# The hidden row of a second-kind layer: three products of 256 columns for each tile and half, in place of one of 512 and one of 256

## What was changed

The wide product is cut in two products of 256 columns, which go into the same columns 0 to 255 as the short one. Nothing is left in columns 256 to 511, so no engine has to add the two parts. Per tile and half the products are now lo x hi, hi x hi and hi x lo, in this order.

The squared ReLU is made straight from the bank by two engines: ScalarE writes relu(a) to `relu2` (with an ACTIVATE in place of a COPY, reading columns 0 to 255), VectorE multiplies a, from the bank, by `relu2` into `sum2` and raises `acc_free`. The separate pass of VectorE over `sum2` and the semaphore `hid_ready` are gone; `hidden_hi` waits for `acc_free` instead.

```diff
@@ hidden, TensorE
                     for kt in kts:
                         for n in range(2):
-                            o, cols = a[n], slice(n * P, (n + 1) * P)
-                            if kt:
-                                pe.matmul(o[:, 0:SEQ], lo[:, kt, cols], hT_hi[:, kt, :], start=False, stop=False)
-                            mm = pe.matmul(o[:, :], hi[:, kt, cols], hT[:, :, kt, :], start=kt == 0, stop=kt == KT - 1)
-                            if not kt:
-                                pe.matmul(o[:, 0:SEQ], lo[:, kt, cols], hT_hi[:, kt, :], start=False, stop=False)
+                            o, cols = a[n][:, 0:SEQ], slice(n * P, (n + 1) * P)
+                            pe.matmul(o, lo[:, kt, cols], hT_hi[:, kt, :], start=kt == 0, stop=False)
+                            pe.matmul(o, hi[:, kt, cols], hT_hi[:, kt, :], start=False, stop=False)
+                            mm = pe.matmul(o, hi[:, kt, cols], hT_lo[:, kt, :], start=False, stop=kt == KT - 1)
@@ ScalarE
-                def cross():
+                def positive():
                     used(1)
                     a = block_of()
                     for n in range(2):
-                        ins = act.copy(cross2[:, n, :], a[n][:, SEQ:2 * SEQ])
-                    ins.then_inc(cross_ready, 1)
+                        ins = act.activation(relu2[:, n, :], a[n][:, 0:SEQ], ACT.Relu)
+                    ins.then_inc(relu_ready, 1)
 
                 def hidden_hi(at, j):
-                    act.wait_ge(hid_ready, q.next("hid"))
+                    q.next("hid")
+                    read_out(q.now("blk"))
                     act.copy(hid2T_hi[:, bass.ds(at, 2), :], sum2[j % 2][:, :, :]).then_inc(hid_hi, 1)
...
-                        cross()
+                        positive()
@@ VectorE
-                    dve.wait_ge(cross_ready, q.next("hid"))
+                    dve.wait_ge(relu_ready, q.next("hid"))
                     for n in range(2):
-                        ins = dve.tensor_tensor(sum2[j % 2][:, n, :], a[n][:, 0:SEQ], cross2[:, n, :], ALU.add)
+                        ins = dve.tensor_tensor(sum2[j % 2][:, n, :], a[n][:, 0:SEQ], relu2[:, n, :], ALU.mult)
                     ins.then_inc(acc_free, 1)
-                    dve.wait_ge(acc_free, q.now("blk") + 2)
-                    dve.scalar_tensor_tensor(sum2[j % 2][:, :, :], sum2[j % 2][:, :, :], 0.0, sum2[j % 2][:, :, :],
-                                             ALU.max, ALU.mult).then_inc(hid_ready, 1)
```

More of the change, by code:

```diff
@@ L290, in build @@
         sum2 = [over("sum2", [P, 2, SEQ], 64)]
-        cross2 = over("cross2", [P, 2, SEQ], 66)
+        relu2 = over("relu2", [P, 2, SEQ], 66)
         grows = cst[0:G_W, C_ROWS:C_ROWS + P]
@@ L361, in build @@
         bgate_in = [sem(f"bgate_in{i}") for i in range(2)]
-        cross_ready = sem("cross_ready")
-        hid_ready = sem("hid_ready")
+        relu_ready = sem("relu_ready")
         hid_hi = sem("hid_hi")
```

## The computation

```python
D_FF_2 = 4 * D_MODEL            # 4096

def hybrid_layer(x, ...):
    ...
    hf = rms_norm_2(x, g_ffn)
    x = x + jnp.square(jax.nn.relu(hf @ w_up)) @ w_down
    return x
```

## Where the time went without the edit

| | |
|---|---|
| median of the runs | 1439.38 us |
| the profiled execution: first to last instruction | 1437.9 us |
| TensorE products busy | 1426.8 us, 7017 products |
| weight loads busy | 1186.0 us |
| VectorE busy | 941.6 us |
| ScalarE busy | 746.9 us |
| products of the hidden rows | L1048 x512, L1047 x448, L1050 x64 |
| all DMA | 257.11 MB, 179 GB/s on average |

### One profiled run, no edit

One profiled execution on the slowest core, in us unless ns is written; L12 is line 12 of the kernel. 1 busy time (PEld: TensorE's weight loads), 2 busy tenths in 40 slices (PEclk: granted clock), 3 DMA queues, 4 the chain that ended last, 5 costly groups with the idle time before them and its releaser, 6 DMA issues.

```text
span 1437.9 us, 19037 instructions
## 1 busy us (share of the span) xinstructions
PE 1426.8 (99%) x7017; PEld 1186.0 (82%) x7017; DVE 941.6 (65%) x1167; ACT 746.9 (52%) x998; POOL 100.8 (7%) x117
## 2 busy tenths in 40 slices
PE   9999999999999999999999999999999999999997
PEld 7788888888788888888888888888888888888886
DVE  6766655446757555446799878764467998787642
ACT  7665544345855444336665445544266654455431
POOL 1211000002111000000220000000002200000001
PEclk9999999999999999999999999999999999999999
DMA  9533755455434755465355566555553555665550
GB/s 337 175 120 116 234 180 198 166 188 167 154 118 151 229 175 183 168 205 187 129 181 176 185 206 208 199 180 200 175 187 126 182 176 184 206 207 200 181 186 29
DMA packets 172582, 257.11 MB, mean 179 GB/s; under 512 B 8518, under 2 KB 90323, under 8 KB 172384
## 3 DMA queue, kind: packets, MB, share of 16 engines
q1 hardware_dynamic: 169152, 248.84, 52.0%
q10 hardware_dynamic: 3168, 6.73, 1.4%
q0 software_dynamic: 192, 0.59, 0.1%
HBM read 255.08 MB, written 1.05 MB: 178 GB/s over the span
## 4 chain that ended last, share of the span: by engine, by line
PE 95%; POOL 1%; DVE 1%; issue 1%; ACT 1%; DMA 0%; ACTq 0%; POOLq 0%; DVEq 0%
PE bank L523 24%; PE bank L525 23%; PE bank L524 23%; PE bank L1048 8%; PE bank L569 4%; PE bank L1047 4%; PE bank L552 1%; PE bank L554 1%; PE bank L553 1%; PE bank L714 1%; POOL cst L2347 1%; PE bank L905 1%; PE bank L671 1%; PE bank L697 1%; PE bank L1050 1%
## 5 line engine op out<-in xcount | busy, mean ns | idle before, releaser
L1654 DVE TENSOR_TENSOR w_lo<-w_raw,w_hi 128x2048 fp32r<-128x2048 f32 (+1 forms) x246 | 536.2, 2184 | 214.7 <-ACT w_hi L1112 211.9
L1112 ACT CAST w_hi<-w_raw 128x2048 fp32r<-128x2048 f32 (+1 forms) x246 | 446.7, 1824 | 232.0 <-PE bank L525 207.5
L523 PE MATMUL bank<-w_hi,hT 128*128 128x512 f32 (+1 forms) x1056 | 418.4, 396 | 0.0
L525 PE MATMUL bank<-w_hi,hT 128*128 128x512 f32 (+1 forms) x1056 | 411.3, 389 | 0.0
L524 PE MATMUL bank<-w_lo,hT 128*128 128x512 f32 (+1 forms) x1056 | 410.7, 389 | 0.0
L525 PEld LDWEIGHTS bank<-w_hi,hT 128*128 128x128 f32 x1056 | 198.6, 188 | 41.4
L523 PEld LDWEIGHTS bank<-w_hi,hT 128*128 128x128 f32 x1056 | 198.8, 188 | 40.2 <-issue 2.3
L524 PEld LDWEIGHTS bank<-w_lo,hT 128*128 128x128 f32 x1056 | 199.0, 188 | 38.1
L1048 PE MATMUL bank<-hT,w_hi 128*128 128x512 f32 x512 | 178.3, 396 | 0.2
L1047 PE MATMUL bank<-hT,w_lo 128*128 128x256 f32 x448 | 125.1, 279 | 0.0
L2288 POOL TENSOR_TENSOR stat<-stat,cst 128x2 f32<-128x2 f32 (+4 forms) x24 | 44.8, 1869 | 960.1 <-DVE stat L1703 831.5
(11 more groups left out here) (271 smaller groups left out, 1603.0 us busy)
## 6 DMA issues: line engine op xcount, KB each, us to landing
w_raw<-in_w_gate SPq DMA_DIRECT2D x108, 512.0 KB, 3.9
w_raw<-in_w_up SPq DMA_DIRECT2D x108, 512.0 KB, 4.5
w_raw<-in_w_down SPq DMA_DIRECT2D x104, 512.0 KB, 4.4
w_raw<-in_w_in SPq DMA_DIRECT2D x86, 512.0 KB, 4.6
w_raw<-in_w_out SPq DMA_DIRECT2D x16, 512.0 KB, 4.2
w_raw<-in_w_branch SPq DMA_DIRECT2D x32, 256.0 KB, 2.8
w_raw<-in_w_o SPq DMA_DIRECT2D x16, 512.0 KB, 4.3
bgate<-in_b_gate ACTq DMA_DIRECT2D x16, 256.0 KB, 3.3
```

Of the source, the lines that this page charges most:

```text
L523: pe.matmul(o, hi[:, kt, rows_of(r)], w_hi[:, s, j, 0:cols], start=begin, stop=False)
L525: mm = pe.matmul(o, lo[:, kt, rows_of(r)], w_hi[:, s, j, 0:cols], start=False, stop=end)
L1112: act.copy(w_hi[:, s, 0:kts, :], w_raw[:, s, 0:kts, :]).then_inc(hi_ready, 1)
L1654: dve.tensor_tensor(w_lo[:, s, 0:kts, :], w_raw[:, s, 0:kts, :], w_hi[:, s, 0:kts, :].bitcast(F32), ALU.subtract).then_inc(lo_ready, 1)
```

## Timing with the edit

Change in run time: +0.33%.

The kernel after takes 1444.28 us, median of five runs (1443.34 to 1445.29), beside 1438.61 us for the kernel before, median of five (1438.42 to 1440.01). The medians lie 5.7 us apart. The ratio of the runs is 1.0033 with a 95% interval of 1.0022 to 1.0045, which is 3.2 to 6.5 us: by the bound of 0.2% a small but real loss. The profiled execution spans 1443.5 us, 5.6 us more than before.

A forecast was written before the change was run, and what follows sets the result against it. TensorE was taken to bound the kernel. Products +0.6, instructions 0, emptying 0 and exposed chain +0.2 us made 1439.38 + 0.8 = 1440.2 us, with a range of 1434.3 to 1445.5 us.

The forecast's parts named there:

- second rival: Hidden-stage products: a fixed cost rides on each product and its load, 0.12 us a step; 1444.8 us, chance 0.25.
- What bounds the kernel: Both changed stages: TensorE bounds them, busy 99% of the span; VectorE and ScalarE hide under it but for two places.
- Part 1: Hidden-stage products: 512 pairs become triples of 0.351 us, 0.0012 us more each, costing 0.6 us; the deciding term.
- s: Distance of starts in an unbroken run of 256-column products, taken as 0.117 us; each 0.001 us is 1.54 us of time.
- Lower bounds: Start distance of 256-column products: 0.112 us from weight loads (-7.1 us), or 0.1133 us, half a 512-column product (-5.0 us).
- first rival: Hidden-stage products: contiguous columns are cheaper and cost goes with columns, 0.1133 us a start; 1434.6 us, chance 0.20.
- Part 2: TensorE's instruction queue: 1024 more instructions cost nothing; if their cover went, gaps would show in front of each block's wait.
- Part 3: Emptying the banks: VectorE loses a pass of 22.1 us, worth 0 since VectorE isn't the bound there.
- third rival: Bank emptying: the shorter emptying pays, at the very most 1438.5 us; it shares the 0.55 chance with the forecast.
- Part 4: Third block of each layer, where TensorE waits for the first bank's emptying: ScalarE's activations replace copies, costing 0.2 us.
- The sign that I named: Profile after, the exposed chain: TensorE would wait for the mult twice, 0.9 to 1.3 us together.
- the bound of 474 ns: ScalarE's activation in the exposed chain: upper limit from one that reads a scale, against 378 ns for a COPY.

The follow-up runs named there:

- e1_emptying_alone: The kernel after with the products of before put back (one of 512, one of 256 columns): 1439.99 us, ratio 1.0002 against the kernel before.
- e_cols128: The kernel after with the products of tiles 1 to 7 cut to 128 columns, the remaining positions left incomplete: 1431.87 us, one run.
- e_cols192: The kernel after with the products of tiles 1 to 7 cut to 192 columns, the remaining positions left incomplete: 1433.77 us, one run.
- e4_one_piece: The kernel before with hT laid out so that the wide product's moving operand is one piece of 512 columns: 1439.84 us, ratio 1.0000.

## Review

### Why the prediction was right or wrong, point by point

The time lies in the range, but not at the forecast of 1440.2 us: it is that of the second rival, 1444.8 us, which I gave a quarter. What I held for likeliest, no more than 0.2% of a change (0.55), did not come. The range held because it had been drawn as far as that rival, not because the forecast was good.

- **What bounds the kernel.** Right. TensorE bound both stages before and after, and `e1_emptying_alone` shows that the emptying did not.
- **Part 1, the products: the step that failed.** The term was mis-sized: I took s = 0.117 us and +0.6 us; it is 0.120 us, and the pace of the blocks makes it +5.2 us. The error can be named. I had two rows for short products in a row, both of 0.12 us, and set them aside for a value obtained by subtraction from a *mixed* sequence, 0.115 us, "a mean over many". But what is left after subtracting the wide product is not what a short one takes in a run of its own: in the mixture the wide one is slower than in its own run (0.235 against 0.2267 us) and the short one faster (0.115 to 0.117 against 0.120). A straight line through runs of one size was there to be drawn, 0.2267 us at 512 columns and 0.174 us at 384 (the products with `lat_hi` and `lat_lo`), which I didn't look at; with the columns taken at 2.4 GHz it gives 0.120 to 0.121 us at 256, and with it the forecast would have been the second rival's or a little above.
- **Lower bounds.** The floor of 0.112 us was real (`e_cols128`, `e_cols192`), and it was no limit on this change. The 0.1133 us of the first rival were wrong on both legs: the two pieces cost nothing (`e4_one_piece`), and a product's cost has a fixed part, so half the columns are not half the time.
- **The second rival's reason.** Its sum was right and half of its reason. The fixed part is there: 3 x 0.120 - 0.3498 = 0.010 us for each of 512 pairs, 5.2 us. Its other half, a load that is late under a short product, is not borne out: loads follow each other at 0.112 us in `e_cols128`, and the fixed part is as large at 512 columns, where a load has 0.227 us, as at 256. The figures of the Trainium skill ("TensorE: Matmul & The Clock Gate", "Back-to-back issue gap") for sustained pairs, from which I estimated 33 us, were six times too much; for 512 columns they have 131 ns, and this trace has 226.7. The section gives its formula N/2.4 + 2.5 ns for a product by itself, and I used it for a stream of pairs. It has the right form, and a fixed part of 2.5 ns where these runs show about 13.3 ns at each of three sizes, so the 1.3 us drawn from it were too little. The measurement decides for 13.3 ns.
- **Part 2, TensorE's instructions.** Right: no gap at the starts of blocks; the distances stay at 0.120 us through them, loops included, since all blocks after the fourth are 5.76 us apart.
- **Part 3, the emptying.** Right in what it is worth. VectorE's busy time falls by 21.7 us against 22.1 expected, and its idle time in front of the split of the weights grows by 20.9 us. ScalarE's wait for TensorE grows by 8.8 us only, where I had said by as much as VectorE saves: ScalarE works as long as before, and its wait grows with the stage. The third rival, that this would pay, is refused by `e1_emptying_alone`: 1.0002.
- **Part 4, the exposed chain.** The term of 0.2 us was nothing. The sign that I named, 0.9 to 1.3 us of waits, came out as 0.6 us, but those are idle times of the weight loads, and I had taken them for what is lost: 2 x 0.37 us are not 0.9. By starts the loss is 0.38 us a layer before and 0.37 after. The ACTIVATE without a scale has a median of 384 ns, by the line L1585 of the kernel after (duration ns min/median/max, first and last start), and the COPY one of 378 ns (mean 378); the bound of 474 ns, of the activation that reads a scale, was far off. No table load was added: L1144 of the kernel after has nine, as L1147 had the earlier trace rows.

```profile
L1585 ACT ACTIVATE relu<-bank x64: 377/384/395, 868.3 to 1349.1; 128x256 f32<-128x256 f32 x64
```

- **The slower side's chance.** I wrote that the two direct rows were on the second rival's side and gave it 0.25 all the same. A direct row of the sequence that is to come, even of only two products, should have had the larger share.

### What to carry to other kernels

On a stage that TensorE bounds, cutting a product in two costs a fixed part for the new one, however much it saves the engines that empty the bank (0.0133 us by the line through runs of one size; 0.010 us was paid here, since a wide and a short product in turn had already taken 0.003 us more than the line says); the saving is worth nothing until TensorE waits for them. To price a run of equal products, take the distance of starts in runs of one size, at two or three sizes, and draw the line; don't subtract within a mixed sequence. Look for a row of the sequence that is to come, and when there is one, believe it before a mean that was worked out.

### What the runs showed of the hardware that I had not expected

- Runs of these products of one size N (fp32r, all 128 rows, a weight load of 128 columns in front of each, granted clock 1.00) start about N/2.4 ns + 13.3 ns apart at 256, 384 and 512 columns (0.120, 0.174 and 0.2267 us).
- Below that there is a floor of 0.112 us for these products: 192 and 128 columns take the same, and 240 nearly the same (blocks of 5.406, 5.400 and 5.417 us). At 256 columns a product is just above it, so it doesn't pay to make products narrower than that.
- In a mixture the two sizes share time in another way than in runs of their own (0.233 to 0.235 us and 0.115 to 0.117 us), and the banks' order turns an alternation of blocks of 5.56 and 5.63 us on and off while the mean moves from 5.597 us by at most 0.024.
- An ACTIVATE with Relu out of a bank takes 384 ns for 256 columns, a COPY 378 ns (medians).
